# Prompt mixer: the spatial gating and the next group's norm take a later place in the order of steps

## The diff under test

The gating (ring places RM) moves behind the queries, keys and key rows (RQ, RK, RKT). Its product with u on VectorE moves behind the gates' steps. The next group's norms on VectorE stand between the gates' steps and this product, where they stood ahead of the v normalisation. Transposes and copies of the next group move from the output gate's and gating's steps to the second key-row step, the gates' step and the two value steps. ScalarE's exponential and logarithm of the gates come one step earlier.

```diff
-RG, RX, RU, RV, RO, RM, RQ, RK, RKT, RE, RVV, RTOT = 0, 1, 3, 5, 7, 9, 11, 13, 15, 17, 18, 20
+RG, RX, RU, RV, RO, RQ, RK, RKT, RM, RE, RVV, RTOT = 0, 1, 3, 5, 7, 9, 11, 13, 15, 17, 18, 20
...
 pe_mixA
             for c in range(2):          # RO
...
-                if g + 1 < NG:
-                    pe_mixN(e, l, g + 1, 0, (c,))
-                else:
+                if g == NG - 1:
                     pe_transpose(e, l * N_PER + N_MIXS, R, (c,))
                 yield
...
-            for c in range(2):          # the gating's matmuls, with
-                ps = fill(RM + c)
...
-                if g + 1 < NG:
-                    pe_mixN(e, l, g + 1, 1, (c,))
-                yield
             for r, w in ((RQ, wq), (RK, wk)):
...
             for j in range(GT):         # RKT
...
+                if g + 1 < NG and j == 1:
+                    pe_mixN(e, l, g + 1, 0, (0,))
+                yield
+            for c in range(2):          # the gating's matmuls
+                ps = fill(RM + c)
...
                 yield
             ps = fill(RE)
...
+            if g + 1 < NG:
+                pe_mixN(e, l, g + 1, 0, (1,))
             yield
             for j in range(GT):         # RVV
...
+                if g + 1 < NG:
+                    pe_mixN(e, l, g + 1, 1, (j,))
                 yield
 act_mixA
...
             for j in range(GT):
-                if g == NG - 1 and j == 1:
-                    act_smp_in(e, l)
-                yield
-            for c in range(2):
-                if g + 1 < NG:
-                    act_mixN(e, l, g + 1, 1, (c,))
-                if c == 1:
+                if j == 1:
+                    if g == NG - 1:
+                        act_smp_in(e, l)
                     e.wait_ge(s_g, 9 * G + 1)
                     e.activation(out=G2, in_=G2, func=AF.Exp, scale=-1.0).then_inc(s_ga, 1)
                     e.wait_ge(s_ga, 2 * G + 1)
                     e.activation(out=G2, in_=G2, func=AF.Ln, bias=1.0).then_inc(s_ga, 1)
                 yield
...
 (the copies act_mixN stand at the same steps as the transposes pe_mixN)
 dve_mixA
...
             for j in range(GT):
-                if g + 1 < NG:
-                    dve_mixN(e, l, g + 1, j)
-                elif j == 0:
+                if g == NG - 1 and j == 0:
                     dve_scale(e, l * N_PER + N_MIXS, xS[:, :], R)
                 yield
             for j in range(GT):
                 vnorm(j)
                 yield
             for c in range(2):
                 act(c)
                 yield
-            for c in range(2):
-                ps = full(RM + c)
-                e.tensor_tensor(out=hT[:, g % 3, 2 * c:2 * c + 2, :], ... in1=uT..., op=ALU.mult)
-                yield
             e.wait_ge(s_ga, 2 * G + 2)
...
             yield                       # the last of four steps of the gates
-            for r in range(2):
+            for j in range(GT):
+                if g + 1 < NG:
+                    dve_mixN(e, l, g + 1, j)
+                yield
+            for c in range(2):
+                ps = full(RM + c)
+                e.tensor_tensor(out=hT[:, g % 3, 2 * c:2 * c + 2, :], ... in1=uT..., op=ALU.mult)
                 yield
             yield
```

More of the change, by code:

```diff
@@ L526, in ring @@
             last = G % NG == NG - 1
-            i = RTOT * G + 2 * (G // NG) + r + (2 if last and r >= RM else 0)
+            i = RTOT * G + 2 * (G // NG) + r + (2 if last and r >= RQ else 0)
             return i % 2, i // 2, i + 1
         def ring_z(l, q):
-            i = RTOT * (NG * l + NG - 1) + 2 * l + RM + q
+            i = RTOT * (NG * l + NG - 1) + 2 * l + RQ + q
             return i % 2, i // 2, i + 1
@@ L632, in pe_mixA @@
                     ps = fill(r + c)
+                    if g == 0 and c == 0:
+                        e.wait_ge(s_wsm, 64 * (l + 1))
+                        e.wait_ge(s_prepv, 2 * (l + 1))
                     e.wait_ge(s_ca, 2 * G + c + 1)
@@ L644, in pe_mixA @@
                 ins.then_inc(s_rfull, 1)
+                if g + 1 < NG and j == 1:
[3 more added lines that the diff above has]
+                ps = fill(RM + c)
+                if c == 0:
+                    e.wait_ge(s_vtok, GT * (G + 1))
+                e.matmul(ps, lhsT=onesb[0:1, 0:128], rhs=bsr[0:1, 2 * c:2 * c + 2, :].unsqueeze(2).to_broadcast([1, 2, GT, 128]),
+                         start=True, stop=False)
+                for hh in range(2):
+                    h = 2 * c + hh
+                    for j in range(GT):
+                        o = hh * GW + j * 128
+                        ins = e.matmul(ps[:, o:o + 128], lhsT=vtok[:, j, h * 128:(h + 1) * 128], rhs=WsT[:, h, :],
+                                       start=False, stop=hh == 1 and j == GT - 1)
+                ins.then_inc(s_rfull, 1)
                 yield
@@ L834, in act_mixA @@
                 e.activation(out=Ktok[p][:, j, :], in_=ps, func=AF.Copy, scale=KS).then_inc(freed(RKT + j), 1)
+                if g + 1 < NG and j == 1:
+                    if g >= 2:
+                        e.wait_ge(s_op, 4 * (G - 1))
+                    act_mixN(e, l, g + 1, 0, (0,))
+                yield
+            for c in range(2):
                 yield
@@ L838, in act_mixA @@
             e.activation(out=Em[:, p, 3, :], in_=ps[:, 24:32], func=AF.Exp, scale=-1.0).then_inc(freed(RE), 1)
+            if g + 1 < NG:
+                act_mixN(e, l, g + 1, 0, (1,))
             yield
             for j in range(GT):
+                if g + 1 < NG:
+                    act_mixN(e, l, g + 1, 1, (j,))
                 yield
@@ L936, in dve_mixA @@
                 act(c)
-                yield
-            for c in range(2):
-                ps = full(RM + c)
-                e.tensor_tensor(out=hT[:, g % 3, 2 * c:2 * c + 2, :], in0=ps.rearrange("p (a x) -> p a x", a=2),
-                                in1=uT[:, 2 * c:2 * c + 2, :], op=ALU.mult).then_inc(s_rf[ring(G, RM + c)[0]], 1)
                 yield
@@ L961, in dve_mixA @@
             yield
-            for r in range(2):
+            for j in range(GT):
+                if g + 1 < NG:
+                    dve_mixN(e, l, g + 1, j)
+                yield
+            for c in range(2):
+                ps = full(RM + c)
+                e.tensor_tensor(out=hT[:, g % 3, 2 * c:2 * c + 2, :], in0=ps.rearrange("p (a x) -> p a x", a=2),
+                                in1=uT[:, 2 * c:2 * c + 2, :], op=ALU.mult).then_inc(s_rf[ring(G, RM + c)[0]], 1)
                 yield
```

## The program it belongs to

```python
def _layer(x, ...):
    h = _rmsnorm(x, g_mix)                      # the norm whose product is hn, transposed to hT
    z_gm, xm, o_pre, ig_pre, fg_pre = split(h @ w_in)
    # group A: spatial gating in chunks of 128 tokens
    u, v = split(gelu(z_gm)); v = _rmsnorm(v, gm_v_g)
    y_gm = u * (tril(ws) @ v + bs)
    # group B: mLSTM
    conv_act = silu(causal_conv(xm))
    q, k = conv_act @ wq, (conv_act @ wk) * 128 ** -0.5
    v = xm @ wv
    ig, lf = ig_pre + b_i, log_sigmoid(fg_pre + b_f)
    hc = _rmsnorm(_mlstm(q, k, v, ig, lf, ...))
    y_ml = sigmoid(o_pre) * (hc + skip * conv_act)
    x = x + concat(y_gm, y_ml) @ w_out
    ...
```

## Baseline

| | us |
|---|---|
| times of three runs | 2308.29, 2432.01, 2420.32 (median 2420.32) |
| the profiled execution: its time, its span on the slowest core | 2315.48, 2313.8 |
| spans of the 8 cores | 2285.9 to 2313.8, granted clock 0.919 to 0.925 |
| busy: PE, DVE, ACT, POOL | 1952.5 (84%), 1074.8 (46%), 910.4 (39%), 634.5 (27%) |
| stretch 190 to 250 us (mixer, layer 0): PE, DVE, ACT busy | 55.62, 46.02, 38.74 of 60.00, granted clock 0.94 |
| stretch 250 to 310 us: PE, DVE, ACT busy | 51.84, 45.61, 36.87 of 60.00, granted clock 0.89 |
| one merged turn, from the first x projection (L579) of a group to that of the next | 274.03 to 311.50 |

### Profiler output for the unedited kernel

One profiled execution on the slowest core, in us unless ns is written; L12 is line 12 of the kernel. 1 busy time (PEld: TensorE's weight loads), 2 busy tenths in 40 slices (PEclk: granted clock), 3 DMA queues, 4 the chain that ended last, 5 costly groups with the idle time before them and its releaser, 6 DMA issues.

```text
span 2313.8 us, 38020 instructions; the slowest of 8 cores (2285.9 to 2313.8 us)
## 1 busy us (share of the span) xinstructions
PE 1952.5 (84%) x12578; PEld 1048.3 (45%) x12578; DVE 1074.8 (46%) x2500; ACT 910.4 (39%) x2030; POOL 634.5 (27%) x918
## 2 busy tenths in 40 slices
PE   3698984467899999999989888674689999999998
PEld 2465652223345454545446565432244454545453
DVE  2478774338744212121247787642595613030306
ACT  2557652345545121211136665523465530203033
POOL 3234331001116242323412333300011241515052
PEclk9799986788999999999998998887799999999999
DMA  9300027849586040301530000675777611212103
GB/s 208 73 2 1 2 45 130 164 134 285 191 211 95 6 64 10 61 13 19 75 52 1 1 1 2 110 145 130 241 239 203 158 36 27 47 23 51 19 1 147
DMA packets 120778, 198.16 MB, mean 86 GB/s; under 512 B 11110, under 2 KB 73510, under 8 KB 120588
## 3 DMA queue, kind: packets, MB, share of 16 engines
q0 software_dynamic: 49120, 63.74, 18.3%
q1 hardware_dynamic: 69164, 127.79, 17.6%
q10 hardware_dynamic: 2304, 4.20, 0.8%
HBM read 237.54 MB, written 22.04 MB: 112 GB/s over the span
## 4 chain that ended last, share of the span: by engine, by line
PE 60%; DVE 14%; DMA 11%; issue 7%; ACT 4%; POOL 2%; another core or an unknown queue 1%; ACTq 1%; DVEq 0%; SPq 0%; POOLq 0%
PE PS L2108 20%; PE PS L2093 19%; PE PS L726 5%; DVE KV L1964 3%; DMA C_s<-C0a 2%; DVE hn L504 2%; DMA qb<-hqd 2%; PE PS L1706 2%; PE PS L579 2%; DMA KV<-cv 2%; DMA Win<-w_in 2%; PE PS L1680 2%; DMA C_s<-C0b 2%; ACT hct L851 1%; PE PS L1782 1%
## 5 line engine op out<-in xcount | busy, mean ns | idle before, releaser
L2164 DVE TENSOR_TENSOR xP<-PS,xP 128x512 f32<-128x512 f32 x256 | 177.0, 691 | 679.3 <-PE PS L2108 679.1
L2108 PE MATMUL PS<-Wdn,aT 128*128 128x512 bf16 (+1 forms) x2176 | 471.7, 379 | 14.8 <-POOL aT L2216 14.8
L2093 PE MATMUL PS<-hfT,Wup 128*128 128x416 bf16 (+1 forms) x2560 | 455.4, 339 | 1.8 <-ACT hfT L2069 1.8
L2128 ACT ACTIVATE rl<-PS 128x416 f32<-128x416 f32 (+1 forms) x320 | 164.6, 514 | 638.9 <-PE PS L2093 636.5
L2093 PEld LDWEIGHTS PS<-hfT,Wup 128*128 128x128 bf16 x2560 | 249.6, 98 | 197.7 <-issue 7.7
L2108 PEld LDWEIGHTS PS<-Wdn,aT 128*128 128x128 bf16 (+1 forms) x2176 | 210.7, 97 | 275.0 <-issue 21.1
L2216 POOL TENSOR_TENSOR aT<-rl 128x416 bf16<-128x416 f32 (+1 forms) x320 | 286.4, 896 | 161.2 <-ACT rl L2128 161.0
L726 PE MATMUL PS<-Wout,hT 128*128 128x512 bf16 x512 | 146.2, 439 | 0.0
L496 POOL TENSOR_SCALAR nsta<-nsta 128x1 f32<-128x1 f32 (+1 forms) x66 | 16.9, 256 | 423.2 <-ACT sqj L491 257.0
L579 PE MATMUL PS<-hT,Win 128*128 128x256 bf16 x1024 | 125.1, 280 | 8.4 <-ACT cacc L776 5.8
L514 PE MATMUL PS<-identb,hn 128*128 128x128 bf16 (+1 forms) x576 | 59.0, 228 | 82.0 <-DVE hn L504 44.7
(11 more groups left out here) (326 smaller groups left out, 2750.2 us busy)
## 6 DMA issues: line engine op xcount, KB each, us to landing
KV<-ck SPq DMA_DIRECT2D x32, 1024.0 KB, 8.3
KV<-cv SPq DMA_DIRECT2D x32, 1024.0 KB, 7.0
qb<-hqd SPq DMA_DIRECT2D x32, 512.0 KB, 5.6
Wup<-w_up POOLq DMA_DIRECT2D x16, 1024.0 KB, 10.4
Wdn<-w_down POOLq DMA_DIRECT2D x16, 1024.0 KB, 16.8
xP<-xp SPq DMA_DIRECT2D x8, 1024.0 KB, 17.9
Win<-w_in POOLq DMA_DIRECT2D x8, 1024.0 KB, 30.9
y_p<-yo SPq DMA_DIRECT2D x16, 512.0 KB, 2.6
```

The lines of the kernel that those rows point to most:

```text
L2093: ins = e.matmul(ps[:, 0:t1 - t0], lhsT=Wup[:, c % 3, kk, fc * 128:(fc + 1) * 128], rhs=hfT[:, kk, t0:t1], start=kk == 0, stop=kk == 7)
L2108: ins = e.matmul(ps[0:rows, :], lhsT=aT[:, fc, j * 128:j * 128 + rows], rhs=Wdn[(2 * fq + fc // 4) % 3][:, fc % 4, hf * 512:(hf + 1) * 512 ...
L2128: e.activation(out=rl[:, q % 2, 0:t1 - t0], in_=PS[:, i % 6, 0:t1 - t0], func=AF.Relu).then_inc(s_ff[i % 6], 1)
L2164: e.tensor_tensor(out=xv, in0=PS[0:ffn_rows(j), i % 6, :], in1=xv, op=ALU.add).then_inc(s_ff[i % 6], 1)
```

## Expected

TensorE and VectorE were taken to alternate in the prompt mixer; waits of -1.1 + 1.4 + 1.5 + 0.8 = +2.6 us, taken as +2.2, gave 31 us over fourteen turns on 2308 us: 2340 us predicted, 2295 to 2385 us.

## Timing with the edit

Run time went up by 2.4%.

The changed kernel is slower: ratio 1.0239 to the kernel before, interval 1.0212 to 1.0266. It takes 2360.5 to 2368.6 us, the kernel before 2306.4 to 2308.3 us, so some 55 us are lost. (Three of the five executions before and one of the five after ran at a lower clock on part of the chip and are left out, which is why the medians, 2420.32 us before and 2363.74 us after, show the opposite.) The granted clock, 0.919 to 0.924 by core, is what it was; TensorE's busy time too, 1957.0 us against 1952.5. What grew is waiting.

A forecast was written before the change was run, and what follows sets the result against it.

The forecast's parts named there:

- within 2%: Whole kernel: the case that the time stays within 2% of the time before, given a chance of 0.60.
- the sum of 31 us from fourteen turns of 2.2 us each: Prompt mixer, seven merged turns per layer: each loses 2.2 us, 31 us in all, on the lowest time before, 2308 us.
- The wait for the masked scores ST: TensorE in each mixer turn: this wait of 1.1 us should go, as two norms leave VectorE's queue ahead of ST.
- 4 us idle: TensorE ahead of the hct transposes: 4 us idle where 2.6 us stood, plus 1.4 us, with only the queries' matmuls as filler.
- A new wait for the norm of 1.5 us: TensorE's transposes after the first output projection wait for an add and a norm, less the keys' products: about 1.5 us.
- A wait of 0.8 us for the copies to hT: Ahead of the next group's first projection: the last transposes' copy to hT directly precedes it, about 0.8 us.
- The sum of +2.6 us a turn: Each mixer turn: -1.1 + 1.4 + 1.5 + 0.8 = +2.6 us.
- The step to +2.2 us: Each mixer turn: +2.6 us lowered to +2.2 us for the earlier start of the chain that makes hct.
- the 1 us allowed: Chain of squares, rsqrt and hct behind the second v normalisation: it can begin at most about 1 us earlier.
- The strongest way to the other side: VectorE's freed 2.56 us per turn reaches hct, new waits hide: 36 us back, 2272 us; faster by over 2%: 0.12.
- The gating's move, taken for a cost in the prediction: Mixer turn: gating matmuls move behind and no longer fill TensorE while squares, rsqrt and hct are made; part of plus 1.4 us.

## Afterwards

### Why the prediction was wrong

The forecast was "within 2%", 2340 us, a loss of 31 us; measured were 2360.5 to 2368.6 us, a loss of 55 us, 2.4%. The time lies inside the stated 2295 to 2385 us, but the loss is 1.8 times the one forecast. Direction and mechanism in the turns were right; the extent was not. A turn is the stretch from one group's first projection to the next group's, in which a group's first half runs beside the second half of the group before; the last stretch of a layer is what follows from group 7 on.

The main cause, shown: the next group's norm stands in VectorE's queue behind a residual add that waits for the first output projection, and TensorE's transposes need that norm. With the two norms alone moved ahead of the gates' steps on VectorE, a turn falls from 39.96 to 37.58 us and the kernel from 1.0239 to 1.0125 of the time before: about half of the loss. The notes of the Trainium skill state that VectorE's queue is strictly first in, first out ("PSUM — Partial Sum Buffer", section "Engine vs sequencer instructions"); the trace agrees: the norm starts at 233.66 us, right behind the add of 233.05 us, though GpSimd had its inverse norm ready at 217.46 us.

The second cause, shown: the load of the memory tokens for the cross attention waits for the last group's gating product. The change issues it 34.1 us into the last stretch of a layer instead of 25.6, and that stretch grew from 72.5 to 80.6 us. With only this load, and the small loads queued behind it, held back to 32.4 us in the kernel before, the stretch took 78.4 us and the kernel 13.6 us more.

The step that failed is the sum of 31 us from fourteen turns of 2.2 us each. It took the last turn of each layer for one like the others and put the load that waits for the moved product at nothing: the two last stretches lost 16.1 us, where the sum had 2 x 2.2 = 4.4. Most of the rest is the 2.2 us itself: 2.91 us were measured, which makes 8.5 us more in twelve turns. Point by point:

- The wait for the masked scores ST, 1.1 us a turn, was to vanish. Right: 0.92 us in the mean before, none after.
- Ahead of the transposes of hct (the memory's normalised output) 4 us idle were estimated instead of 2.6. Right: 3.71 us (a wait for caT, the activated convolution, 1.30, and one for hct, 2.41). The queries' matmuls as filler brought the wait for caT, which was not named.
- A new wait for the norm of 1.5 us. Right in kind, 1.80 us measured, and the largest term.
- A wait of 0.8 us for the copies to hT. 1.28 us: there are two of them, one of 0.62 us ahead of the third set of transposes and one of 0.66 us ahead of the next projection, and only the second was counted.
- The sum of +2.6 us a turn was close to the measured +2.91. The step to +2.2 us, for the earlier start of the chain that makes hct, was wrong. That chain does start 1.8 us earlier in the mean (its first small product on VectorE 17.8 us into the turn, 19.7 before), more than the 1 us allowed, since GpSimd's power operation on the second v normalisation takes 0.54 us in the mean after and 1.35 before; but the memory's matmuls ahead of it end earlier by as much (17.9 us into the turn, 19.7 before), so the time from them to the hct transposes stays 4.5 us, and less of it is filled.
- Of the fourteen turns, twelve lost 2.91 us each (34.9 us). The other two lie in the last stretches, where there is no next norm and the turn's sum should not have applied. The sum followed the compute engines only; that SyncE's queue waits for the moved gating product, as its own waits show (22.8 us in two waits before, 41.1 after), was not in it. The first turn of layer 1, also outside the sum, lost 2.7 us.
- The strongest way to the other side, that the time freed on VectorE carries through and the new waits hide behind the output projections, did not happen: the transposes stand between two output projections in TensorE's own order, and TensorE idles ahead of them.
- The gating's move, taken for a cost in the prediction, is cheap in the turns: with the norm put back and the gating late a turn takes 37.77 us against 37.05. With the norm late, the late gating even saves 1.6 us a turn (41.58 us with the gating early, 39.96 with it late). Its price is the memory load.

Of the 55 us, then, about 28 come from the norm's place behind the add and about 14 to 16 from the memory load. The rest is the other half microsecond of each turn (37.58 against 37.05, 6.4 us) and the first turn of layer 1 (2.7 us), which is back at 31.5 us when the norm, its transposes and its copies are put back. No run took the half microsecond apart, and the earlier step of the gates' exponentials was not tried by itself.

### What to carry to other kernels

When work is moved to "behind" something on one engine, look at what that engine's queue holds just ahead of the new place: an instruction there that waits for the consumer's own earlier work (here an add waiting for TensorE's output projection) turns a free move into a round trip, and TensorE pays it as idle time. Then list everyone who waits for the moved result, DMA queues included, since a buffer shared with a later load makes a product's time the load's time. Add up the ends of a loop (first and last turn) separately from its steady turns, and compare waits, not busy shares: VectorE's busy share was 46% before and after.

### What the runs showed of the hardware

Behind a wait, the same matmuls can cost more. With the whole change TensorE idles 1.4 us for hn in one turn, and the output projection behind it takes 1.89 us for its eight matmuls; the stretches view of that projection grants 1.00, the upper level of 2.4 GHz:

```profile
235.20:237.20 2.00, 2.00 (x12) 0.89 (x12) 1.15 (x1) 0.60 (x1) 1.20 (x2) 1.00 0.00 0
```

With the gating put back early and the norm left late it idles 2.4 us at the same place, and the same projection takes 3.52 us at a granted 0.51, the lower level of 1.2 GHz. Of the 96 such turns of all cores, this projection took about twice its time (over 2.8 us) in 24 with the whole change, in 88 with the gating put back, and in none of those read with the norms ahead, where the wait is gone. The length of the wait does not settle it alone: 8 turns with the gating put back idled 2.9 us in the mean and still ran it in 1.89 us. Less work also stands ahead of the wait there, and no run separates the two.

Over all turns of that kernel the time that is not idle grew from 32.64 to 33.56 us for the same matmuls. That, a wait for hn of 2.77 us instead of 1.80, one for hct of 3.18 us instead of 2.41 and a new one of 0.27 us for hT, less the 1.30 us for caT that are gone, make up the 1.6 us by which its turn is longer than that of the whole change (41.58 against 39.96).
